# Order of the set-up ahead of the first layer: x, its first norm and two weight pieces lead

## The edit

The loads are put in another order: the identity and a column of constants first, then x as two transfers (one for each token tile), the rows of the first gain and two weight pieces, and behind these the tables, the other parameter rows and the next two weight pieces. The first layer has its own list of steps, `FIRST`, in which both token tiles are squared and transposed ahead of the first weight split and of the first product. The preparation of the parameters and tables is cut into five steps (`set`), which stand behind the dense steps 1, 3, 4, 5 and 6 of the first layer. The arithmetic is the same.

```diff
--- before.py
+++ after.py
+FIRST = [("sq", 0, 0), ("sq", 0, 1), ("xt", 0, 0, 0), ("xt", 0, 0, 1), ("rs", 0, 0), ("sq", 0, 2), ("xt", 0, 1, 0),
+         ("sq", 0, 3), ("rs", 0, 1), ("xt", 0, 1, 1), ("rn", 0, 0), ("sh", ("in", 0)), ("xm", 0, 0, 0), ("xm", 0, 0, 1),
+         ("nl", 0, 0, 0), ("nl", 0, 0, 1), ("rn", 0, 1), ("sl", ("in", 0)), ("dh", 0), ("sh", ("in", 1)),
+         ("xm", 0, 1, 0), ("xm", 0, 1, 1), ("sl", ("in", 1)), ("nl", 0, 1, 0), ("nl", 0, 1, 1), ("dh", 1)]
+SETUP_AFTER = {("d", 1): 0, ("d", 3): 1, ("d", 4): 2, ("d", 5): 3, ("d", 6): 4}
...
-        out += [(LAYERS[n - 1], s) if s[0] in ("wl", "dl") else (L, s) for s in steps if n or s[0] != "wl"]
+        out += [(LAYERS[n - 1], s) if s[0] in ("wl", "dl") else (L, s) for s in (steps if n else FIRST)]
         start = PLANS[L[0]].entry + 1
-        out += [(L, s) for s in order[start:len(order) - 8]]
+        for s in order[start:len(order) - 8]:
+            out.append((L, s))
+            if n == 0 and s in SETUP_AFTER:
+                out.append((L, ("set", SETUP_AFTER[s])))
...
     add("ident", np.eye(P))
+    add("minus_half", np.full((P, 16), -0.5))
...
         @block.sync
-            sp.dma_start(const[:, :], a["consts"][:, 0:SHARED]).then_inc(setup_const.sem, 16)
-            sp.dma_start(const_1, a["consts"][:, SHARED:SHARED + ONCE]).then_inc(setup_const.sem, 16)
-            for i, (names, n) in enumerate(((ROWS1, NR1), (ROWS2, NR2))):
...
-            sp.dma_start(xv, a["x"][0].rearrange("(t p) n -> p t n", p=P)).then_inc(setup_x.sem, 16)
+            EARLY = CONST_AT["causal"][0]
+            sp.dma_start(const[:, 0:EARLY], a["consts"][:, 0:EARLY]).then_inc(setup_const.sem, 16)
+            for t in range(TT):
+                sp.dma_start(xv[:, t], a["x"][0, t * P:(t + 1) * P]).then_inc(setup_x[t].sem, 16)
...
+            def load_tables():
+                sp.dma_start(const[:, EARLY:SHARED], a["consts"][:, EARLY:SHARED]).then_inc(setup_tables.sem, 16)
+                sp.dma_start(const_1, a["consts"][:, SHARED:SHARED + ONCE]).then_inc(setup_tables.sem, 16)
+                for i, names in enumerate((ROWS1, ROWS2)):
+                    at = 0
+                    for name, rows in names:
+                        if name != "norm_g":
+                            load_rows(i, at, name, rows, setup_dma)
+                        at += rows
+
+            load_rows(0, 0, "norm_g", 8, setup_gain)
...
                 for n, piece in enumerate(PLANS[L[0]].pieces[:RING]):
+                    if n == 2 and before is None:
+                        load_tables()
...
         @block.tensor
             def d(L, o, halves_left=None):
+                if (L, o) == ((0, 0), 3):
+                    pe.wait_ge(setup_par.sem, 2)
...
-            pe.wait_ge(setup_const.sem, 32)
-            pe.wait_ge(setup_dma.sem, ROWS_LANDED)
-            for i, n in enumerate((NR1, NR1, NR2, NR2)):
-                mm = pe.transpose(bank[0][:, i * P:i * P + n], par_rows[0:n, i, :], ident[0:n, 0:n])
-            mm.then_inc(setup_pe.sem, 1)
+            def parameters_turned(L, i):
+                if i == 0:
+                    pe.wait_ge(setup_dma.sem, ROWS_LANDED)
+                    pe.wait_ge(setup_par.sem, 1)
+                    for i, n in enumerate((NR1, NR1, NR2, NR2)):
+                        mm = pe.transpose(bank[3][:, i * P:i * P + n], par_rows[0:n, i, :], ident[0:n, 0:n])
+                    mm.then_inc(setup_pe.sem, 1)
+
+            parts["set"] = parameters_turned
+            pe.wait_ge(setup_const.sem, 16)
+            pe.wait_ge(setup_gain.sem, 16)
+            pe.transpose(bank[3][:, 0:8], par_rows[0:8, 0, :], ident[0:8, 0:8]).then_inc(setup_pe.sem, 1)
...
         @block.scalar
-            act.wait_ge(setup_shared.sem, SHARED_LANDED)
...
-            act.activation(trig[:, :, :, :], trig[:, :, :, :], ACT.Sin).then_inc(setup_act.sem, 1)
+            def set_up(L, i):
+                if i == 1:
+                    act.wait_ge(setup_shared.sem, SHARED_LANDED)
...
+                elif i == 3:
+                    act.wait_ge(setup_dve.sem, 2)
+                    act.activation(trig[:, :, :, :], trig[:, :, :, :], ACT.Sin).then_inc(setup_act.sem, 1)
...
         @block.vector
+            def set_up(L, i):
+                if i == 0:
+                    dve.wait_ge(setup_pe.sem, 2)
...
+                    dve.tensor_scalar(g_, g_, 0.5, None, ALU.mult).then_inc(setup_par.sem, 1)
+                elif i == 1:
+                    dve.wait_ge(setup_shared.sem, SHARED_LANDED)
...
+                    dve.wait_ge(setup_tables.sem, 32)
+                    setup_link(tt(ang[:, :, :], over(pos_f[:, :], n_f), again(cst("inv_freq"), TT), ALU.mult))
+                elif i < 4:
+                    angles(i - 2)
+                else:
+                    factors()
...
             dve.wait_ge(setup_pe.sem, 1)
+            setup_link(dve.tensor_copy(par1[:, 0, 0:8], bank[3][:, 0:8]))
+            dve.sem_inc(setup_par.sem, 1)
...
         @block.gpsimd
             def d1(L, o):
                 if o == 3:
+                    pool.wait_ge(setup_tables.sem, 32)
```

More of the change, by code:

```diff
@@ L502, in shape_constants @@
     add("inv_freq", np.tile((10000.0 ** (-np.arange(M_ROPE // 2) / (M_ROPE // 2))).astype(f), (P, 1)))
-    add("minus_half", np.full((P, 16), -0.5))
     add("eps", np.full((P, 8), EPS))
@@ L929, in build @@
         setup_dma = Signal("setup_dma")
-        setup_x = Signal("setup_x")
+        setup_x = [Signal(f"setup_x{t}") for t in range(TT)]
+        setup_gain = Signal("setup_gain")
+        setup_tables = Signal("setup_tables")
+        setup_par = Signal("setup_par")
         setup_pe = Signal("setup_pe")
@@ L939, in build @@
         pool_half = stack.enter_context(nc.semaphore("pool_half"))
-        ROWS_LANDED = 16 * (len(ROWS1) + len(ROWS2))
+        ROWS_LANDED = 16 * (len(ROWS1) + len(ROWS2) - 1)
         SHARED_LANDED = 16 * (5 + 2)
@@ L957, in x_ready @@
             if L == (0, 0) and m == 0:
-                return setup_x.sem, 16
+                return setup_x[i // 2].sem, 16
             if m == "end":
@@ L989, in _, with load_rows @@
         def _(sp):
-            sp.dma_start(const[:, :], a["consts"][:, 0:SHARED]).then_inc(setup_const.sem, 16)
-            sp.dma_start(const_1, a["consts"][:, SHARED:SHARED + ONCE]).then_inc(setup_const.sem, 16)
-            for i, (names, n) in enumerate(((ROWS1, NR1), (ROWS2, NR2))):
[L993 to L1000, removed]
-            sp.dma_start(xv, a["x"][0].rearrange("(t p) n -> p t n", p=P)).then_inc(setup_x.sem, 16)
+            EARLY = CONST_AT["causal"][0]
+            sp.dma_start(const[:, 0:EARLY], a["consts"][:, 0:EARLY]).then_inc(setup_const.sem, 16)
+            for t in range(TT):
+                sp.dma_start(xv[:, t], a["x"][0, t * P:(t + 1) * P]).then_inc(setup_x[t].sem, 16)
+            def load_rows(i, at, name, rows, done):
+                src = a[name]
+                if len(src.shape) == 3:
+                    src = src.rearrange("l w c -> l (w c)")
+                sp.dma_start(par_rows[at:at + rows, 2 * i:2 * i + DEPTH, :],
+                             src.rearrange("l (r c) -> r l c", c=P)).then_inc(done.sem, 16)
+            def load_tables():
[8 more added lines that the diff above has]
+            load_rows(0, 0, "norm_g", 8, setup_gain)
             def load(L, piece):
@@ L1146, in first_product @@
                         pe.matmul(acc, lhs(k)[0], h_low[:, k], start=False, stop=(k == KD - 1))
-                return mm
             def tokens_out(o, blk):
@@ L1647, in _ @@
                 pe.sem_inc(filled_[b].sem, PLANS[0].per_layer[b])
-            pe.wait_ge(setup_const.sem, 32)
-            pe.wait_ge(setup_dma.sem, ROWS_LANDED)
-            for i, n in enumerate((NR1, NR1, NR2, NR2)):
-                mm = pe.transpose(bank[0][:, i * P:i * P + n], par_rows[0:n, i, :], ident[0:n, 0:n])
-            mm.then_inc(setup_pe.sem, 1)
+            assert PLANS[0].uses["d", 3] == [(3, 0)]
+            def parameters_turned(L, i):
[9 more added lines that the diff above has]
+            pe.transpose(bank[3][:, 0:8], par_rows[0:8, 0, :], ident[0:8, 0:8]).then_inc(setup_pe.sem, 1)
             for L, step in program("PE"):
@@ L1946, in _ @@
                           allow_slow_non_contiguous=True).then_inc(setup_shared.sem, 16)
-            act.wait_ge(setup_shared.sem, SHARED_LANDED)
[L1948 to L1952, removed]
-            act.activation(trig[:, :, :, :], trig[:, :, :, :], ACT.Sin).then_inc(setup_act.sem, 1)
+            def set_up(L, i):
+                if i == 1:
+                    act.wait_ge(setup_shared.sem, SHARED_LANDED)
+                    neg_a = par2[:, :, PAR2["neg_a"]:PAR2["neg_a"] + 8]
+                    act.activation(neg_a, neg_a, ACT.Exp)
+                    act.wait_ge(setup_dve.sem, 1)
+                    act.activation(lam_e, lam_s, ACT.Exp).then_inc(setup_act.sem, 1)
+                elif i == 3:
```

(63 more changed lines are left out.)

## What the kernel has to compute

```python
def hybrid_layer(x, norm_g, w_in, attn_lambda, attn_subln_g, conv_w, w_branch, w_out, layer):
    h = rms_norm(x, norm_g)                      # (1, 256, 1024)
    proj = h @ w_in                              # (1, 256, 8704)
    ...                                          # attention, convolution, retention on slices of proj
    return x + (merged @ w_out).astype(x.dtype)

def second_block(x, positions, ...):
    cos, sin = rope_tables(positions)
    for l in range(DEPTH):
        ...
```

## Baseline

| | us |
|---|---|
| median of 3 runs | 2137.24 |
| lowest, highest | 2133.75, 2140.63 |
| profiled execution: time, span | 2141.97, 2140.2 |
| TensorE busy in the span | 2048.2 (96%) |
| VectorE, ScalarE, GpSimd busy | 1183.7, 870.4, 201.0 |
| mean granted TensorE clock | 0.979 of full speed |

### Its profile

The page is one execution under the profiler, slowest core; times in us unless marked ns, Lnnn a source line. Parts: engine busy times, 40 slices in busy tenths (PEclk is TensorE's granted clock), DMA queues, the critical chain, the costliest instruction groups (busy, mean ns, idle before and its releaser), DMA issues.

```text
span 2140.2 us, 38391 instructions
## 1 busy us (share of the span) xinstructions
PE 2048.2 (96%) x16700; PEld 1906.5 (89%) x16700; DVE 1183.7 (55%) x1541; ACT 870.4 (41%) x1264; POOL 201.0 (9%) x218
## 2 busy tenths in 40 slices
PE   4999999999989999999999999999999999999998
PEld 4999989899979998889988899899988999888997
DVE  4466345574365556854535655655568545356555
ACT  3444224444144345654332434433446443324343
POOL 0300012100100001310111000000003201110000
PEclk9999999999999999999999999999999999999999
DMA  4455444454445655433324556555545233235564
GB/s 160 151 168 168 158 155 160 139 173 146 156 146 183 192 179 158 142 100 101 110 88 131 154 188 182 173 166 189 183 156 159 84 108 107 99 111 161 182 188 137
DMA packets 347582, 320.53 MB, mean 150 GB/s; under 512 B 9899, under 2 KB 317592, under 8 KB 347416
## 3 DMA queue, kind: packets, MB, share of 16 engines
q1 hardware_dynamic: 345640, 317.60, 46.8%
q10 hardware_dynamic: 1776, 0.48, 0.1%
HBM read 317.01 MB, written 1.05 MB: 149 GB/s over the span
## 4 chain that ended last, share of the span: by engine, by line
PE 94%; DVE 1%; DMA 1%; ACT 1%; issue 1%; POOL 1%; ACTq 0%; SPq 0%; DVEq 0%; POOLq 0%
PE banks L1087 25%; PE banks L1088 24%; PE banks L1089 24%; PE banks L1082 9%; PE banks L1537 3%; PE banks L1108 3%; PE banks L1265 1%; PE banks L1252 1%; POOL stat_all L2517 1%; ACT ring_high L1665 1%; DMA pos_i<-in_positions 1%; PE banks L1603 0%; PE banks L1261 0%; PE banks L1258 0%; PE banks L1141 0%
## 5 line engine op out<-in xcount | busy, mean ns | idle before, releaser
L1968 DVE TENSOR_TENSOR ring_low<-ring,ring_high 128x2048 fp32r<-128x2048 f32 x272 | 628.1, 2310 | 400.1 <-ACT ring_high L1665 398.5
L1087 PE MATMUL banks<-h_high,ring_high 128*128 128x256 f32 x2720 | 781.7, 287 | 0.0
L1088 PE MATMUL banks<-hT_low,ring_high 128*128 128x256 f32 x2720 | 771.1, 283 | 0.0
L1089 PE MATMUL banks<-h_high,ring_low 128*128 128x256 f32 x2720 | 770.6, 283 | 0.0
L1665 ACT ACTIVATE ring_high<-ring 128x2048 fp32r<-128x2048 f32 x272 | 519.2, 1909 | 212.7 <-PE banks L1089 137.9
L1087 PEld LDWEIGHTS banks<-h_high,ring_high 128*128 128x128 f32 x2720 | 523.4, 192 | 6.6 <-issue 2.7
L1088 PEld LDWEIGHTS banks<-hT_low,ring_high 128*128 128x128 f32 x2720 | 523.5, 192 | 1.8 <-issue 0.5
L1089 PEld LDWEIGHTS banks<-h_high,ring_low 128*128 128x128 f32 x2720 | 523.1, 192 | 0.0
L1665 ACT ACTIVATE scratch<-banks 128x256 f32<-128x256 f32 (+3 forms) x302 | 130.6, 450 | 331.9 <-PE banks L1108 127.8
L1087 PE MATMUL banks<-ring_high,h_high 128*128 128x256 f32 (+1 forms) x768 | 243.9, 318 | 2.3 <-DVE hT_low L1968 2.3
L1088 PE MATMUL banks<-ring_low,h_high 128*128 128x256 f32 (+1 forms) x768 | 237.4, 309 | 0.0
(11 more groups left out here) (191 smaller groups left out, 1862.4 us busy)
## 6 DMA issues: line engine op xcount, KB each, us to landing
ring<-in_w_in SPq DMA_DIRECT2D x122, 1024.0 KB, 5.0
ring<-in_ffn_w_gu SPq DMA_DIRECT2D x176, 512.0 KB, 4.8
ring<-in_ffn_w_down SPq DMA_DIRECT2D x44, 1024.0 KB, 4.8
ring<-in_w_out SPq DMA_DIRECT2D x16, 1024.0 KB, 4.8
ring<-in_w_branch SPq DMA_DIRECT2D x12, 1024.0 KB, 4.9
ring<-in_w_br_mla SPq DMA_DIRECT2D x4, 1024.0 KB, 5.1
ring<-in_w_br_fox SPq DMA_DIRECT2D x4, 1024.0 KB, 4.9
ring<-in_w_br_dn SPq DMA_DIRECT2D x4, 1024.0 KB, 5.0
```

Source lines behind the costliest of these rows:

```text
L1087: pe.matmul(acc, lhs[0], rhs[0], start=start, stop=False)
L1088: pe.matmul(acc, lhs[0], rhs[1], start=False, stop=False)
L1089: return pe.matmul(acc, lhs[1], rhs[0], start=False, stop=stop)
L1968: return dve.tensor_tensor(o, i0, i1, op)
```

## Measured

The edit saved 0.66% of the run time.

The kernel with the change takes 2126.54 us (median of 7 runs, 2118.65 to 2127.55); the kernel before takes 2139.65 us in the runs beside it (7 runs, 2133.75 to 2142.34). The ratio is 0.9934, with a 95% interval of 0.9919 to 0.9948: some 14 us are gained (the means of the seven runs lie 14.0 us apart, the medians 13.1). The median lies just beyond the slow end of the forecast range (2112.5 to 2125).

What follows compares the result with a forecast made beforehand. The prediction took TensorE to bound the kernel, busy without a gap from 45.6 to 94 us and mostly waiting before. Its terms, 13 + 7 - 1 = 19 us gained, gave 2118 us, range 2112.5 to 2125.

Steps and rivals of the forecast that it cites:

- The first weight piece lands at 10 to 12 us: Kernel start: 2.1 MB ahead of the first product, at some 300 GB/s; first product near 17 us, 13 us gained.
- The chain behind the landing: Before the first product: the piece's high and low parts, norm's low parts and second tile's norm on VectorE; product near 17 us.
- The halves run on end: First two half products: second finds its norm done; 48 matmuls in about 8 us against 15.4, another 7 gained.
- The transposes between the products: Parameter transposes, 0.89 us, move in between the products and cost that.
- The rest of the preparation fits into VectorE's idle time: Some 8 us in small pieces fits beside the products; VectorE is busy 19.76 us of 48.4.
- All of it carries to the end: After the start: the whole 19 us gain stays, since later stages don't depend on the start.
- The warning case: Five preparation steps in the weight splits' in-order lists each make TensorE wait 5 us or so: about 2143 us; slower, chance 0.02.

## Looking back

### Why the forecast had the mechanism right and the size too large

The forecast was 19 us off a time of 2137.24 us, so 2118 us with a range of 2112.5 to 2125; measured were 2126.54 us, against 2139.65 us for the kernel before.

The main cause of the gain, as the runs show it: the first dense product starts 8.3 us earlier (21.95 instead of 30.21 us), and the two half products in front of the dense steps take 7.4 us instead of 14.9. Of these 7.5 us, 4.6 are gained since the second token tile's norm is done ahead of them, and 2.9 since more of their matmuls run at the higher clock. Less 0.5 us for the parameter transposes between the products, the same work starts 15.3 us earlier than in the kernel before at dense step 2. This lead is 15.6 us at 180 us, and nothing later in the program gives it back.

Each of the three parts is needed for it; they were taken back one at a time. With the preparation of tables and parameters put back in front, all of the gain was gone (ratio 1.0009, 0.9999 to 1.0019), since ScalarE takes its list in order and the squares of x stood behind the sine until 29.35 us. With the old step order the lead was 7.2 us, since the squares waited for the weight split and the second norm fell between the half products. With the old load order it was 11.0 us, since x and the first weight piece landed later.

Point by point:

- "The first weight piece lands at 10 to 12 us, so the first product starts near 17 us, 13 us gained." This is the step that failed: the piece was there, and its split started, only at 15.94 us, and 8.3 us were gained. The chain behind the landing was sized rightly (5 to 7 us forecast; 15.94 to 21.95 us measured). The forecast had counted the seven small loads of parameters and positions on ScalarE's queue by their bytes, 0.5 MB at some 300 GB/s. They cost far more: SyncE's queue moved 2.63 MB in the first 16 us with them and 4.82 MB without them. With these loads issued near 17 us instead, the piece was split at 10.00 us, the first product started at 16.12 us, and the lead was 20.2 us, for a forecast of 19. So the time that the forecast missed at the start was in that one term. What it is about the small loads that holds up the others is open: the small packets themselves took 14.8% of the DMA engines' time in these 16 us, less than half of the 36.8 points of it that SyncE's queue lost.
- "The halves run on end, about 8 us against 15.4, another 7 gained." Right: 7.40 against 14.88 us, 7.5 gained, with no gap between them. The clock was left between two values, and where it rises decides some of it: the matmuls follow every 0.12 us instead of 0.21 from 25.53 us on, 3.6 us behind the first. With the small loads near 17 us that took 5.5 us and the halves 8.24 us.
- "The transposes between the products cost 0.9 us." Right in kind: 0.62 us of work, and 0.5 us of the lead (15.74 us at the second part of dense step 0, 15.26 at dense step 2).
- "The rest of the preparation fits into VectorE's idle time." Right: in the first 108 us no wait of TensorE is on a preparation step. VectorE is busy 28.56 us from 45.6 to 94 us instead of 19.76.
- "All of it carries to the end." Right: from 110 us on the lead never falls below 15.6 us in the profiled execution; it even grows to 19.1 us. That growth is not the change's: the profiled execution of the changed kernel had a mean granted clock of 0.986, that of the kernel before 0.979, and two variants whose profiled execution had 0.980 (small loads behind step 1; old load order) had leads of 18.3 and 11.0 us at 180 us and of 18.2 and 11.2 us at the end.
- The warning case, splits held up in the in-order lists by the preparation (2143 us), did not come about in the changed kernel. Its mechanism is real: with the small loads issued behind dense step 1, ScalarE and VectorE waited for the last of them, a weight piece issued beside them landed after 11.8 us, the splits and the sine came late, and TensorE lost 2.8 us.

The miss of 8.5 us is then 3.4 us of lead (15.6 instead of 19), 2.4 us of base and 2.5 us by which the medians lie closer than the lead. The forecast took its 19 us off 2137.24 us, the median of three runs; over seven runs the kernel before has 2139.65. The medians lie 13.1 us apart where the lead is 15.6; single runs of the kernel before differ by some 8 us, and at the same mean clock of 0.979 the gain is 15.0 us (four runs each, 2141.9 and 2127.0 us).

### What to carry to other kernels

At the start of a kernel the order of each in-order list matters as much as the order of the loads: work that needs only an early load should not stand behind a wait for a late one. Do not price small loads by their bytes alone, and issue them where nothing urgent is in flight or about to be issued, yet well ahead of their first use. When each run's time moves by more than the effect, compare the leads at the same piece of work in two traces, and the times of runs with the same mean clock, rather than two medians.

### What the runs showed of the hardware

- 1775 packets with 0.48 MB in all, issued on one queue at the start, went along with a loss of 2.2 MB in 16 us on the other queue, though their own packets took only 14.8% of the engines' time. Issued later, behind dense step 1, they kept a weight piece that was issued at 35.89 us on the other queue from moving a packet until after 40.5 us, while the engines were busy for 10.6% (36 to 40 us). Which property of them costs most (short rows, the many descriptors, broadcast to 128 partitions), and where the other queue is held up, was not tried.
- The time of one and the same kernel moves with the mean granted clock of TensorE. In 16 runs of the kernel before, the five of 2141.59 us and above had 0.979 or 0.980 of full speed, and the two of 2136.25 us and below had 0.984 and 0.986. The changed kernel took 2126.54 to 2127.55 us at 0.979 and 2121.82 to 2122.84 us at 0.986. So the change is worth some 15 us at 0.979 (2141.9 less 2127.0, four runs each) and some 14 us at 0.986 (one run of 2136.25 less 2122.3). The Trainium skill (TensorE: Matmul & The Clock Gate, "What's actually happening") says that the moment at which the gate opens varies from run to run; that fits with these figures, but no run here shows what decides it.
